# Six slots in place of eight in the ring of gathered expert rows

**Profile.** The page is one execution under the profiler, slowest core; times in us unless marked ns, Lnnn a source line. Parts: engine busy times, 40 slices in busy tenths (PEclk is TensorE's granted clock), DMA queues, the critical chain, the costliest instruction groups (busy, mean ns, idle before and its releaser), DMA issues.

```text
span 3125.5 us, 29430 instructions
## 1 busy us (share of the span) xinstructions
PE 2813.5 (90%) x8372; PEld 1405.8 (45%) x8372; DVE 2162.4 (69%) x5250; ACT 1398.9 (45%) x3908; POOL 1231.6 (39%) x1168
## 2 busy tenths in 40 slices
PE   8999688998899989998999889988998899988887
PEld 4444464553455435543554345534554355433332
DVE  1168428876777777867887688767877777666664
ACT  3134234454444444444445454544445445444443
POOL 1000005444444444444444444444444444444442
PEclk9999899999999999999999999999999999999999
DMA  3014329999999999999999999999999999999998
GB/s 133 24 35 162 122 80 391 411 402 421 421 417 412 402 421 420 410 405 421 421 408 400 421 421 405 402 422 421 414 413 407 421 419 404 394 421 422 421 421 334
DMA packets 185678, 1134.79 MB, mean 363 GB/s; under 512 B 19248, under 2 KB 45488, under 8 KB 54192
## 3 DMA queue, kind: packets, MB, share of 16 engines
q0 software_dynamic: 147456, 1073.81, 83.3%
q1 hardware_dynamic: 38064, 59.16, 5.4%
HBM read 1118.22 MB, written 14.68 MB: 362 GB/s over the span
## 4 chain that ended last, share of the span: by engine, by line
PE 44%; DMA 27%; DVE 8%; ACT 6%; issue 2%; POOL 1%; POOLq 0%; ACTq 0%; DVEq 0%
PE bank L1278 28%; DMA ring_mem<-in_experts,work 27%; PE bank L1247 6%; DVE ring_mem L1092 4%; PE bank L1237 4%; PE bank L1123 3%; ACT L822 2%; ACT work L853 1%; POOL ring_mem L688 1%; PE bank L1216 1%; ACT work L849 1%; ACT work L847 1%; ACT L847 1%; PE bank L1192 1%; ACT work L822 0%
## 5 line engine op out<-in xcount | busy, mean ns | idle before, releaser
L1278 PE MATMUL bank<-ring_mem,work 128*128 128x512 f32 x4096 | 1928.5, 610 | 181.5 <-ACT work L853 179.6
L688 POOL DMA_INDIRECT ring_mem<-in_experts,work x1024 | 1165.3, 1138 | 1403.8 <-PE bank L1278 1325.8
L1092 DVE CUSTOM_DVE_ANT_0 ring_mem<-ring_mem,work 128x1024 f32<-128x1024 f32 x1024 | 1253.1, 1224 | 558.2 <-DMA ring_mem<-in_experts,work 556.0
L1278 PEld LDWEIGHTS bank<-ring_mem,work 128*128 128x128 f32 x4096 | 746.4, 193 | 1139.3 <-issue 683.3
L847 ACT ACTIVATE work<-work 128x1 f32<-128x1 f32 x1024 | 206.8, 202 | 1227.0 <-DVE work L1092 1221.6
L853 ACT ACTIVATE work<-kept,work 128x128 f32<-128x128 f32 x1024 | 412.1, 402 | 33.6
L849 ACT ACTIVATE work<-work 128x1 f32<-128x1 f32 x1024 | 301.6, 295 | 33.2
L1247 PE MATMUL bank<-late,work 128*128 128x256 f32 x1024 | 238.1, 387 | 7.5 <-DVE work L995 6.3
L1247 PEld LDWEIGHTS bank<-late,work 128*128 128x128 f32 x1024 | 198.8, 194 | 62.9 <-issue 29.2
L388 PE MATMUL bank<-ring_mem,late 128*128 128x512 f32 x512 | 221.9, 592 | 1.1 <-PEq L197 1.1
L1123 PEld LDWEIGHTS bank<-work 128*128 128x128 f32 x1080 | 149.2, 193 | 130.4 <-issue 70.7
(11 more groups left out here) (246 smaller groups left out, 1760.2 us busy)
## 6 DMA issues: line engine op xcount, KB each, us to landing
ring_mem<-in_experts,work POOLq DMA_INDIRECT x1024, 13.7
ring_mem<-in_w_query SPq DMA_DIRECT2D x16, 576.0 KB, 4.6
late<-in_wc SPq DMA_DIRECT2D x16, 512.0 KB, 3.4
kept_tiles<-late SPq DMA_DIRECT2D x12, 512.0 KB, 6.6
work<-kept_tiles SPq DMA_DIRECT2D x42, 128.0 KB, 7.4
x_all<-in_w_out SPq DMA_DIRECT2D x1, 4096.0 KB, 14.1
work<-in_x SPq DMA_DIRECT2D x8, 512.0 KB, 11.1
out<-work SPq DMA_DIRECT2D x8, 512.0 KB, 7.8
```

Of the source, the lines that this page charges most:

```text
L688: G.indirect_dma_start(ring[k % RING], None, a["experts"], bass.IndirectOffsetOnAxis(ap=pick_now[:, k:k + 1], axis=0)).then_inc(got[k % RI ...
L1092: V.tensor_tensor_reduce(out=row, in0=row, in1=hf_tile[t % 2], scale=1.0, scalar=0.0, op0=ALU.mult, op1=ALU.add, accum_out=dots[:, k:k + 1 ...
L1278: m = PE.matmul(sums[t % 2][half], diag[k % DIAGS], ring[k % RING][:, DM + half * HALF:DM + (half + 1) * HALF], start=(q == 0), stop=(q == ...
```

**Old kernel.**

- median of 3 runs: 3126.5 us (3124.31 to 3133.7)
- profiled execution: 3127.29 us, span 3125.5 us
- busy PE / DVE / ACT / POOL: 2813.5 / 2162.4 / 1398.9 / 1231.6 us
- mean rate of the DMA engines: 363 GB/s over the span
- gathers: 1,024, 1073.81 MB; from 471.8 us on
- mean granted TensorE clock: 0.978 of full speed

**Reference program.**

```python
def block(h_t):                       # 128 tokens
    ...                               # queries, scores, top 16 of each of 8 heads
    gates = jax.nn.softmax(top_s, axis=-1).reshape(T, PEER_HEADS * PEER_TOPK)
    u = expert_u[experts]             # (T, 128, 1024)
    act = jax.nn.gelu(jnp.einsum('td,tkd->tk', h_t, u), approximate=False)
    vv = expert_v[experts]            # (T, 128, 1024)
    return jnp.einsum('tk,tkd->td', gates * act, vv)
```

**Change tried.** The ring has six slots in place of eight; the memory kept for it stays that of eight. Slot and semaphore of a gather, which were the pick's number k in its head modulo 8, are now the gather's number g in the whole run modulo 6, as 6 doesn't divide 16. The gather of pick g waits for the use of pick g-6.

```diff
-RING = 8
+RING = 6
+RING_MEM = 8
...
-        ring_mem = sb("ring_mem", RING * 2 * DM)
+        ring_mem = sb("ring_mem", RING_MEM * 2 * DM)
...
-                                pool.wait_ge(X["used"], t * PICKS + j * TOPK + (USED0 + k - RING + 1))
-                                G.indirect_dma_start(ring[k % RING], None, a["experts"],
-                                                     bass.IndirectOffsetOnAxis(ap=pick_now[:, k:k + 1], axis=0)).then_inc(got[k % RING], 16)
+                                g = t * PICKS + j * TOPK + k
+                                pool.wait_ge(X["used"], USED0 + g - RING + 1)
+                                G.indirect_dma_start(ring[g % RING], None, a["experts"],
+                                                     bass.IndirectOffsetOnAxis(ap=pick_now[:, k:k + 1], axis=0)).then_inc(got[g % RING], 16)
...
-                        dve.wait_ge(got[k % RING], (n * TOPK + k) // RING * 16 + 16)
-                        row = ring[k % RING][:, 0:DM]
+                        g = t * PICKS + q
+                        dve.wait_ge(got[g % RING], g // RING * 16 + 16)
+                        row = ring[g % RING][:, 0:DM]
...
-                            m = PE.matmul(sums[t % 2][half], diag[k % DIAGS], ring[k % RING][:, DM + half * HALF:DM + (half + 1) * HALF],
+                            m = PE.matmul(sums[t % 2][half], diag[k % DIAGS], ring[(t * PICKS + q) % RING][:, DM + half * HALF:DM + (half + 1) * HALF],
```

**Forecast.** Transfer bandwidth was taken to bound the expert stage. Dips of 5.0 and 3.2 us, 8.2 us a tile, gave 57 us over seven tiles, smaller dips a few more: 3187 us, slower by 1.9%, 8 chances in 10 for 3145 to 3240 us.

**After the run.** Change in run time: +3.0%.

| | before (8 slots) | after (6 slots) |
|---|---|---|
| median | 3129.08 us | 3224.07 us |
| span of the profiled execution | 3125.5 us | 3220.8 us |
| ratio | | 1.0303, 95% interval 1.0291 to 1.0316 |

A forecast was written before the change was run, and what follows sets the result against it.

The forecast's parts named there:

- the bandwidth of the DMA engines sets the time: In the expert stage, the 16 DMA engines are full in most stretches and move 421 to 423 GB/s.
- steady stretches cost nothing: Median landing of 8.7 us stays above the 5.9 us of idle engines, so steady stretches stay full.
- the median from issue to landing falls by two transfers: Gather queue: two slots fewer remove 2 x 2.49 = 5.0 us of queue, so 13.7 us becomes 8.7 us.
- the new numbering of the slots: Slot and semaphore numbering of the gathers was said to add no wait of its own.
- two dips of the DMA rate: Stretches with DMA engines short or nearly so; 8.2 us lost a tile, 57 us over seven tiles with token mixing.
- The dip at picks 64-95: Where TensorE was busy all the time and landing fell to 5.4 us, the whole 5.0 us is lost.
- The one at picks 32-63: Second dip: landing of 7.7 us becomes 2.7 us, 3.2 us under what an idle queue needs.
- a smaller one: Dips besides the two counted, said to add a few us.

**Why the prediction was right in direction and mechanism, and too small.**

The kernel is slower by 95 us (3129.08 to 3224.07 us) because six slots no longer bridge the stretches in which TensorE frees slots more slowly than the DMA engines fill them, three in each of the seven tiles that carry the token mixing of the next one. In the clearest, 9.4 us passed in one tile without a slot coming free; the DMA engines ran out of queued gathers, and two gathers' bytes ended 6.1 us apart in place of 2.49 us, the time that the transfer of one takes. Such a tile takes 13.7 us more on average. The prediction said 3187 us, 60 us slower, with 3145 to 3240 us as the range.

- **That the bandwidth of the DMA engines sets the time, and steady stretches cost nothing.** Right. With six slots the steady rows still show 422 GB/s, and the last tile, without mixing work, takes 324.4 us against 324.0 us. A queue shorter by two gathers is as good as a long one while it isn't empty.
- **That the median from issue to landing falls by two transfers, from 13.7 to 8.7 us.** Nearly: 9.6 us, so 4.1 us in place of 5.0.
- **That the new numbering of the slots is free.** Right as far as it matters: with the same numbering and seven slots the kernel took 27 us more than before, not 95.
- **That the loss sits in two dips of the DMA rate, 5.0 and 3.2 us, 8.2 us a tile.** This is the term that was mis-sized; it measured 13.4 us a tile in tiles 1 to 6. The dip at picks 64-95, put at 5.0 us, measured 4.2 us. The one at picks 32-63, put at 3.2 us, measured 5.2 us. A third, at picks 0-31, was passed over as a smaller one and measured 3.6 us; the rest is 0.5 us. The error of the second could have been seen beforehand: in the kernel before, the row at 1260 to 1280 us already had a DMA share of 0.99 and 392 GB/s, so little of the look-ahead was left there. The estimate took instead the lowest landing time of one 20 us window (7.7 us) and counted how far it would fall below 5.9 us. Nor are 5.9 us a floor: single gathers of the kernel before landed in 5.4 us. The third could have been seen too: picks 16-23 took 22.4 us with eight slots, against 19.9 us at full rate.
- **What was missing is how long a slot is held after its landing.** Time to landing says how much queue there is, and no more. With eight slots TensorE's use ended 4.8 us after landing in the last tile, and 8.0 us at picks 8-15, 10.4 us at 40-47 and 10.8 us at 72-79 of the others. The whole round from issue to the end of use is no better guide: in the last tile it was 19.7 us with eight slots and 14.7 us with six, each time 0.2 to 0.3 us under the slots' number times 2.49 us. It contains the queue, and the queue takes up whatever isn't needed. In the three bursts it went over the 19.9 us of eight slots before the change (23.1, 25.2 and 24.4 us), which says that the DMA engines were running short there already.
- **The slower half of the range was the likelier one.** Taken away one after the other, the slots cost 27 us for the eighth, 68 us for the seventh and 192 us for the sixth, when the last tile too falls out of step (343.3 us). The prediction charged at most 2.49 us a slot in each dip and named no way to a larger loss. That 3224 us lies within the range owes more to its width than to the sum: one dip was put too high, one too low, and one left out.

TensorE's clock is no rival of weight. It ran at half speed (1.2 GHz) for 137.3 us of the execution before and 144.7 us of the one after, 7.4 us more, which is at most 3.7 us of its time.

Two things stay open. When three quarters of the matmuls of the output projection, which stand beside picks 69-76, were left out, six against eight slots cost 74 us in place of 95, so TensorE's work beside the gathers is part of what holds a pick; but only 1.4 of the 3.6 us a tile that this saved came from the stretch that was cut. And spreading the projection over more picks left the price of the two slots at 97 us. Whether it is the amount of the work or its bunching that holds the slots isn't settled. Nor is it all TensorE's own work: in each of the seven tiles the longest stall, ahead of pick 40, has TensorE idle for 3.4 us on average before the change and 3.8 us after it, until ScalarE has finished a step of the token mixing. No run moved that step; it is what one would try first to win the slots back. That the work for the next tile is what holds the slots is shown by the last tile, which has none and lost 0.4 us.

**What to carry to other kernels.**

Size a ring by its slowest stretch and not by the mean. Look for the longest time in which the consumer frees no slot, and ask whether the gathers that are queued at its start last through it; here 7 to 9 us without a free slot were bridged by eight slots and not by six. A quiet tile was content with six slots of 2.49 us each (14.9 us) and lost 19 us with five (12.5 us). Neither the median time to landing nor the mean round from issue to use tells how many slots are to spare, as both contain the queue.

If the transfer engines show a shortfall in some stretch (a share of 0.99, or 392 where others have 421 GB/s), there is hardly a spare slot, however long the median time to landing looks. Count such stretches through one whole period of the program, small ones too. What one costs isn't a full transfer time for each slot: in tiles 1 to 6 the first slot cost 3.2 us a tile where three stretches in full would be 7.5 us, two slots cost 13.4 us against 14.9 us, and three cost 36.6 us against 22.4 us, as the quiet stretches fell short too. A burst's cost shows in good part behind it, where the consumer would have caught up.

**What the runs showed of the hardware.**

- How many gathers wait in the queue didn't change the rate at which the engines move them. In the last tile, a landing time of 15.0 us (eight slots) went with 421 GB/s and one of 10.3 us (six slots) with 422 GB/s.
- The first gather, 1.049 MB, issued to idle engines with the next 1.4 us behind it, landed 5.9 us after its issue, while gathers in a queue follow each other every 2.49 us. The Trainium skill, page "DMA: Bandwidth & Descriptors", section "Anatomy of one DMA — SWDGE (gpsimd) path", gives a fit of 2.0 us plus the bytes at 436 GB/s, an estimate of 4.4 us for this size; the traces show 5.9 us here from the issue on GpSimd, which itself takes 1.1 us of it, and 5.4 us for the quickest gather of the kernel before, both longer than the fit.
- In the burst shown above the mean granted TensorE clock was 0.93 with eight slots and 0.87 with six. It fell to half speed (1.2 GHz) for 3.4 us at 1580.6 us, 1.2 us after a wait of 3.6 us had ended, and with six slots for 6.8 us at 1624.0 us, within a wait of 3.9 us. The same four matmuls of 128x128 ran at full clock in the first case and at half in the second, and took 0.27 and 0.42 us each. Over the whole span TensorE was busy 2840.5 us in place of 2813.5 us for the same instructions; the mean granted clock was 0.978 in both.
